# A hybrid decoder layer: 128 instead of 96 stationary columns in the expert matmuls

**Profiler page.** One profiled execution on the slowest core, in us unless ns is written; L12 is line 12 of the kernel. 1 busy time (PEld: TensorE's weight loads), 2 busy tenths in 40 slices (PEclk: granted clock), 3 DMA queues, 4 the chain that ended last, 5 costly groups with the idle time before them and its releaser, 6 DMA issues.

```text
span 1853.8 us, 26640 instructions
## 1 busy us (share of the span) xinstructions
PE 1798.6 (97%) x9208; PEld 1377.1 (74%) x9208; DVE 1575.7 (85%) x1492; ACT 1158.0 (62%) x895; POOL 188.4 (10%) x168
## 2 busy tenths in 40 slices
PE   6999999999899989999999999999999999999996
PEld 6899999898667866677777777777777777777773
DVE  5898889898866469898998998999999999899894
ACT  5434555445453146777777777777777777777773
POOL 2000000000000010131121121111112112112000
PEclk9999999999999999999999999999999999999997
DMA  4322222222044249999999999999999999999963
GB/s 126 87 70 78 68 79 79 68 79 69 24 125 159 113 146 355 394 394 401 397 398 389 371 386 378 373 368 377 382 361 380 381 374 367 383 362 377 383 255 109
DMA packets 170387, 485.07 MB, mean 262 GB/s; under 512 B 12216, under 2 KB 94136, under 8 KB 137519
## 3 DMA queue, kind: packets, MB, share of 16 engines
q1 hardware_dynamic: 162606, 461.52, 65.8%
q0 software_dynamic: 7744, 23.08, 5.5%
HBM read 469.88 MB, written 18.87 MB: 264 GB/s over the span
## 4 chain that ended last, share of the span: by engine, by line
PE 89%; DVE 5%; DMA 3%; ACT 1%; issue 1%; SPq 0%; ACTq 0%; DVEq 0%; POOLq 0%
PE ps L886 18%; PE ps L887 18%; PE ps L888 18%; PE ps L592 17%; PE ps L728 4%; PE ps L553 3%; PE ps L620 2%; PE ps L901 2%; DMA raw_weights<-in_w_down_dram 1%; PE ps L785 1%; PE ps L787 1%; PE ps L786 1%; PE ps L972 1%; DVE mixer_weights_lo L1398 1%; DVE conv_out_fm L1500 1%
## 5 line engine op out<-in xcount | busy, mean ns | idle before, releaser
L1795 DVE TENSOR_TENSOR weights_lo<-raw_weights,weights_hi 128x2048 fp32r<-128x2048 f32 x384 | 870.3, 2287 | 97.7 <-ACT weights_hi L1218 95.9
L1218 ACT ACTIVATE weights_hi<-raw_weights 128x2048 fp32r<-128x2048 f32 x384 | 732.9, 1917 | 247.2 <-PE ps L888 221.6
L886 PE MATMUL ps<-weights_hi,expert_rows_t_hi 128*96 128x512 f32 x1024 | 403.9, 394 | 6.1 <-DVE weights_lo L1795 3.1
L887 PE MATMUL ps<-weights_lo,expert_rows_t_hi 128*96 128x512 f32 x1024 | 401.6, 392 | 0.0
L888 PE MATMUL ps<-weights_hi,expert_rows_t_lo 128*96 128x512 f32 x1024 | 401.4, 392 | 0.0
L886 PEld LDWEIGHTS ps<-weights_hi,expert_rows_t_hi 128*96 128x96 f32 x1024 | 165.4, 162 | 76.0 <-issue 4.1
L888 PEld LDWEIGHTS ps<-weights_hi,expert_rows_t_lo 128*96 128x96 f32 x1024 | 165.3, 161 | 70.7
L887 PEld LDWEIGHTS ps<-weights_lo,expert_rows_t_hi 128*96 128x96 f32 x1024 | 165.7, 162 | 68.0
L592 PE MATMUL ps<-u_hi,mixer_weights_hi 128*128 128x264 f32 (+1 forms) x752 | 207.1, 329 | 2.5 <-DVE q_fm L1431 1.7
L886 PE MATMUL ps<-weights_hi,hidden_t_hi 128*96 128x512 f32 x512 | 203.1, 397 | 2.3 <-DVE hidden_t_lo L1801 2.3
L592 PE MATMUL ps<-u_lo,mixer_weights_hi 128*128 128x264 f32 (+1 forms) x752 | 202.0, 322 | 0.0
(11 more groups left out here) (285 smaller groups left out, 2121.9 us busy)
## 6 DMA issues: line engine op xcount, KB each, us to landing
raw_weights<-in_w_gate_up_dram SPq DMA_DIRECT2D x256, 1024.0 KB, 7.9
raw_weights<-in_w_down_dram SPq DMA_DIRECT2D x128, 1024.0 KB, 8.1
mixer_weights<-in_w_in_dram SPq DMA_DIRECT2D x64, 512.0 KB, 4.1
mixer_weights<-in_w_rnn_out_dram SPq DMA_DIRECT2D x8, 512.0 KB, 4.4
w_o_half<-in_w_o_dram SPq DMA_DIRECT2D x2, 2048.0 KB, 10.5
mixer_weights<-in_w_conv_out_dram SPq DMA_DIRECT2D x8, 512.0 KB, 3.7
x_sb<-in_x_dram SPq DMA_DIRECT2D x4, 512.0 KB, 5.4
h_tm<-in_x_dram SPq DMA_DIRECT2D x1, 2048.0 KB, 14.5
```

Source lines behind the costliest of these rows:

```text
L886: mm(out, lhsT=hi[:, k, 0:SLOTS], rhs=w_hi[:, s % SPL, w], start=start, stop=False)
L887: mm(out, lhsT=hi[:, k, 0:SLOTS], rhs=w_lo[s % RAW][:, w], start=False, stop=False)
L1218: A(w_hi[:, s % SPL, :], raw[s % RAW][:], ACT.Copy).then_inc(sem("hi_done"), 1)
L1795: TT(w_lo[s % RAW][:], raw[s % RAW][:], w_hi[:, s % SPL, :].bitcast(F32), ALU.subtract).then_inc(sem("lo_done"), 1)
```

**Old kernel.**

- time, median of 3 runs: 1853.84 us
- the profiled execution: time, span: 1855.5 us, 1853.8 us
- whole span, busy: PE 1798.6 (97%), VectorE 1575.7 (85%), ScalarE 1158.0 (62%), GpSimd 188.4 us (10%)
- stretch 800 to 1000 us, busy: PE 200.00, weight loads 142.11, VectorE 183.63, ScalarE 147.81, GpSimd 28.89 us
- the same stretch: granted TensorE clock 1.00, DMA share 1.02, 394 GB/s
- chain that ended last: PE 89% (the three matmul lines of `three` 18% each), VectorE 5%, DMA 3%

**Reference program.**

```python
def expert_block(args):
    xblk, e = args
    gu = xblk @ w_gu[e] + b_gu[e]                       # w_gu[e]: 1024 x 2048
    gate, up = gu[:, :D_FF], gu[:, D_FF:]
    gate = jnp.minimum(gate, SWIGLU_LIMIT)
    up = jnp.clip(up, -SWIGLU_LIMIT, SWIGLU_LIMIT)
    hdn = (up + 1.0) * (gate * jax.nn.sigmoid(SWIGLU_ALPHA * gate))
    return hdn @ w_dn[e] + b_dn[e]                      # w_dn[e]: 1024 x 1024
```

**Patch.** The three places that name the stationary operand's first 96 columns now name all 128, and the matmuls write 128 partitions of PSUM instead of 96; the readers of PSUM still take 96. The last 32 columns of the four tiles are cleared once by GpSimd, and TensorE waits for that. The bias selector is written 128 columns wide.

```diff
@@ GpSimd, moves(0)
                         pool.wait_ge(sem("bias_padded"), 2)
+                        for n, t in enumerate((xt_hi, xt_lo)):
+                            g.memset(t[:, :, SLOTS:P].bitcast(F32), 0.0).then_inc(sem("columns_cleared"), 1)
+                            pool.wait_ge(sem("columns_cleared"), n + 1)
+                    if isinstance(r, int) and e == 2:
+                        pool.wait_ge(sem("slot_gates_done"), 1)
+                        for n, t in enumerate((ht_hi, ht_lo)):
+                            g.memset(t[:, :, SLOTS:P].bitcast(F32), 0.0).then_inc(sem("columns_cleared"), 1)
+                            pool.wait_ge(sem("columns_cleared"), n + 3)
@@ TensorE, three()
-                mm(out, lhsT=hi[:, k, 0:SLOTS], rhs=w_hi[:, s % SPL, w], start=start, stop=False)
-                mm(out, lhsT=hi[:, k, 0:SLOTS], rhs=w_lo[s % RAW][:, w], start=False, stop=False)
-                return mm(out, lhsT=lo[:, k, 0:SLOTS], rhs=w_hi[:, s % SPL, w], start=False, stop=stop)
+                mm(out, lhsT=hi[:, k, :], rhs=w_hi[:, s % SPL, w], start=start, stop=False)
+                mm(out, lhsT=hi[:, k, :], rhs=w_lo[s % RAW][:, w], start=False, stop=False)
+                return mm(out, lhsT=lo[:, k, :], rhs=w_hi[:, s % SPL, w], start=False, stop=stop)
@@ TensorE, gate_up()
-                        last = three(ps[0:SLOTS, j, :], u, s0 + u, j * 512, xt_hi, xt_lo, False, start=u == 0)
+                        last = three(ps[:, j, :], u, s0 + u, j * 512, xt_hi, xt_lo, False, start=u == 0)
                         if u == GU_U - 1:
-                            last = mm(ps[0:SLOTS, j, :], lhsT=sel_g[:, 0:SLOTS], rhs=b_hl[:, j * 512:(j + 1) * 512],
+                            last = mm(ps[:, j, :], lhsT=sel_g[:], rhs=b_hl[:, j * 512:(j + 1) * 512],
@@ TensorE, down()
                 pe.wait_ge(sem("y_ready"), n)
+                pe.wait_ge(sem("columns_cleared"), 4)
@@
-                            last = three(ps[0:SLOTS, 4 + j, :], 2 * v + k, s0 + v,
+                            last = three(ps[:, 4 + j, :], 2 * v + k, s0 + v,
@@ TensorE, experts(), before the first gate_up
+                pe.wait_ge(sem("columns_cleared"), 2)
@@ VectorE, select()
-                dve.tensor_copy(buf[:, 0:SLOTS], selbase[:, ds(e, 1)].to_broadcast([P, SLOTS])).then_inc(sem(signal), 1)
+                dve.tensor_copy(buf[:], selbase[:, ds(e, 1)].to_broadcast([P, P])).then_inc(sem(signal), 1)
```

**Forecast.** The prediction took TensorE to bound the expert loop, with the matmul distance unchanged. It summed 1853.8 us before, 1.7 us at the seams and 0.3 us of waits to 1855.8 us, range 1853.0 to 1861.0 us.

**After the run.** Run time went down by 0.61%.

The changed kernel takes 1842.07 us (median of 4 runs, 1840.76 to 1842.51) against 1854.07 us for the kernel before beside it (4 runs, 1853.67 to 1854.61): ratio 0.9939, 95% interval 0.9927 to 0.9952. It is faster by 12.0 us.

The account below looks back on a forecast made before the run.

Parts of the forecast that it names:

- That TensorE bounds the expert loop: Expert loop: TensorE busy 200.00 of 200 us from 800 to 1000 us; 4,736 matmuls alone about 1,090 of 1,854 us.
- the seams: Twice per expert, eight short transposes stand ahead of a wide load; 64 times 0.027 us, or 1.7 us more.
- That the distance is the same at 96 and at 128 columns: Expert loop: matmuls start 0.23 us apart, as in the 128-column output projection, so the change neither costs nor gives time.
- The rows chosen: Output-projection matmuls, 128x128 against 128x512 in the same type, read as starting 0.23 us apart.
- That the longer load stays hidden: Expert loop: stationary load grows from 162 to 188 ns, yet fits under the 230 ns between matmul starts.
- the sum: Whole kernel: 1853.8 + 1.7 + 0.3, so 1855.8 us, within 0.2%, chance 0.79.
- The memsets, waits and selector: Additions beside the columns: memsets 0.25 us each, early or during expert 1; 0.3 us for waits; selector copy off the path.
- The 0.3 us allowed for the waits: Head of each down projection, 32 new waits for a semaphore long reached; 0.3 us allowed.
- The strongest way to the other side: Expert loop: traffic holds up the wider load, 2 ns on each of 4,736 matmuls, 9.5 us, thus 1865 us; slower 0.16.
- The chance of 0.05 for faster: Whole kernel: a gain would need the distance between expert-loop matmuls to fall below 0.23 us; chance 0.05.
- the one sentence that was wrong: On a gain in the expert loop: it needs a distance below 0.23 us, which no stage with 128 columns shows.

**Why the prediction was wrong, point by point.**

**The main cause of the measured outcome.** A matmul with 512 moving columns starts 226.7 ns after the one before it when the stationary operand has all 128 columns, and 230.0 ns after it when it has 96. The gain comes from that distance: of the 4,736 such matmuls in the expert loop, those that had settled each gained 3.3 ns. From 1004 us to 1782 us of the kernel before, 22 experts take 35.37 us each; after the change they take 34.99 us (1001.03 to 1770.88 us). That is 0.38 us, times the 31 experts behind the first 11.8 us, against 12.0 us measured. With the memsets, waits and selector of the change but 96 columns the kernel took 1853.96 us against 1852.62 us before; with 128 columns in the gate and up half alone it took 1845.49 us, and 1842.05 us when the added columns held ones instead of zeros.

**That TensorE bounds the expert loop** was right. Both traces have it busy for all of the stretch from 800 to 1200 us, at a granted clock of 1.00, and what the matmuls gained came out at the end: 4,736 times 3.3 ns is 15.6 us, less 1.7 us at the seams and 1.4 us of settling (both below) 12.5 us, against 12.0 us measured. Supply kept up with the quicker pace, at DMA shares of 1.01 and 1.02 as before.

**That the distance is the same at 96 and at 128 columns** is the step that failed. It was put as: the output projection has the full shape and its matmuls also start 0.23 us apart, and no stage with 128 columns shows less. Both halves of that rest on starts written to 0.01 us: 226.7 and 230.0 ns both read as 0.23. Two starts cannot carry a difference of 1.4% that is multiplied by 4,736. The rows chosen were also a poor sample, from a run of only eleven matmuls (639.75 to 642.05 us), which averages 230.0 ns. A long run with 128 columns stood in the same trace, in the timeline of TensorE in the branch projections:

```profile
539.75 0.39 PE L728 MATMUL ps<-rnn_hi,mixer_weights_lo 128*128 128x512 f32 x1
...
557.43 0.39 PE L728 MATMUL ps<-conv_act_hi,mixer_weights_lo 128*128 128x512 f32 x1
```

There are 78 distances in 17.68 us, 226.7 ns each. Set against 230.0 ns in the expert loop and multiplied by 4,736, this gives 15.6 us less; with the 1.7 us for the seams it would have been a forecast of about 1840 us. But choosing this row needs hindsight. The input projections, also with 128 columns in the same type and at a granted clock of 1.00, ran more slowly than the expert loop:

```profile
75.82 0.40 PE L592 MATMUL ps<-u_lo,mixer_weights_hi 128*128 128x512 f32 x1
...
86.50 0.39 PE L592 MATMUL ps<-u_hi,mixer_weights_lo 128*128 128x512 f32 x1
```

These are 46 distances in 10.68 us, 232.2 ns each (231.8 ns once settled), and taken over to the expert loop they would have forecast some 9 us more. So the trace of the kernel before showed that 128 columns do not have one distance, and its two long examples pointed opposite ways; which one the experts would follow only the run told.

**That the longer load stays hidden** was right, but it was taken for the whole question. The mean load went from 162 to 188 or 189 ns and the distance got shorter. The Trainium skill ("TensorE: Matmul & The Clock Gate", LDWEIGHTS) has a load take its columns divided by 1.2 GHz; 32 columns would be 26.7 ns, and the trace agrees, with 26 to 27. For a whole load it would be about 107 ns at 128 columns by that rule, where the trace has 188 or 189, so here it holds for the difference alone. But length does not order the distances: with 127 columns in the gate and up half, whose load also takes 188 ns, and 120 in the down half, the distance there was 233.4 ns and the kernel took 1869.26 us.

**The seams** are the turns, eight short transposes ahead of a wide load, twice for each expert. Sized at 27 ns each, they were right. From the last matmul before a turn to the second behind it the mean of 55 turns was 1.127 us before and is 1.154 us after; 27 ns, twice for each expert, are 1.7 us. A second term was not in the sum: the dozen distances behind a turn average 228.8 ns in the gate and up half and 228.3 ns in the down half before 226.7 ns is reached. That is about 25 and 20 ns, or another 1.4 us over the experts.

**The memsets, waits and selector** were right as a nothing: 0.31 or 0.32 us for each memset where 0.25 was forecast, and ratio 1.0009 (0.9999 to 1.0018) with them alone. The 0.3 us allowed for the waits is too small for these runs to show.

**The strongest way to the other side** was sought on the slower side only, a load slowed by the traffic, at 1865 us. The mean load in the expert loop is 188 to 189 ns after and the longest single one between 790 and 1760 us 192 ns, well under the 226.7 ns between starts. The chance of 0.05 for faster rested on the one sentence that was wrong.

**What stays open.** That 128 columns made the expert loop quicker is shown; why is not. The measured distances, averaged over 26 to 28 experts from about 790 to 1760 us without the wide one right behind a turn, are:

| stationary columns | distance, ns | load, ns |
|---|---|---|
| 64 | 230.0 | 135 |
| 80 | 233.1 | 149 |
| 96 | 230.0 | 162 |
| 104 | 229.2 | 169 |
| 112 | 233.4 (229.7 straight behind 104) | 174 |
| 120 | 233.2 | 182 |
| 127 | 233.3 | 188 |
| 128 | 226.7 once settled | 189 |

The number of columns does not order these by itself. The kernel with 127 columns ran at 226.7 ns in the last unit of its first expert, behind a wait of 1.44 us, and at 233.3 ns in the unit before it and in all later experts; the kernel with 112 columns ran at 228.9 ns behind the turn of the second expert and at 233.4 ns behind the later ones; and 128 columns took about 232 ns in the input projections of the mixer. What puts a row of matmuls on one pace or the other stays open.

Stationary columns and output partitions were always changed together, so these runs do not tell the load's side from the output's. The Trainium skill ("TensorE: Matmul & The Clock Gate", Weight-path perf modes) says that a quicker form of load is switched on when the weights are exactly 128 columns wide and not FP32. Nothing here supports it as the cause. These rows of the trace write the operand as f32 (the kernel declares it float32r), the loads at 128 columns are no shorter (188 ns at 127 columns, 188 or 189 at 128), and 127 columns reached 226.7 ns too. A test that parts load from output was not tried.

**What to carry to other kernels.**

When an engine is busy all the time, cost its work by the distance between starts, averaged over 50 or more of them: 226.7 and 230.0 ns look the same in two neighbouring rows, and the 3.3 ns were 12 us here. Take that average from the very stage that changes, for another stage with the same shapes can run at another pace: with 128 columns the branch projections had 226.7 ns and the input projections about 232 ns. Where a stationary operand has spare columns in its tile, filling it to 128 is worth a run (zeros and ones did equally well); nearly full was the worst case here, since 127 and 120 columns in the two halves took 1869 us and 128 took 1842. Fewer columns bought nothing: 64 ran no quicker than 96.

**What the runs showed of the hardware that was not expected.**

The distance between back-to-back matmuls of 512 moving columns does not rise or fall steadily with the stationary columns: 230.0, 233.1, 230.0, 229.2, 233.4, 233.2, 233.3 and 226.7 ns at 64, 80, 96, 104, 112, 120, 127 and 128 in the steady expert loop. Nor does one number of columns have one distance. Behind a turn, 128 columns need about a dozen matmuls to come down to 226.7 ns. In one trace 112 columns settled at 228.9 ns in the second expert and at 233.4 ns in the later ones, and in another 127 columns ran at 226.7 ns in the last unit of the first expert and at 233.3 ns in the unit before it and the later experts. The single distances repeat in a pattern: at 96 columns 230.9, 231.7, 228.3 and 229.1 ns over and over, at 112 columns 236.7, 231.6 and 231.7 ns, while at 128 columns all are 226.7 ns. The Trainium skill ("TensorE: Matmul & The Clock Gate", Back-to-back issue gap) puts an isolated gap for 512 columns at about 216 ns, and a sustained row of pairs of load and matmul at about 131 ns. Such rows settled at 226.7 ns or more in every trace here, and the measurement decides.
